# Small TensorE products of a RetNet/Mamba-2/MoE step issued in pairs on different parts of the array

**Trace summary.** One profiled execution on the slowest core, in us unless ns is written; L12 is line 12 of the kernel. 1 busy time (PEld: TensorE's weight loads), 2 busy tenths in 40 slices (PEclk: granted clock), 3 DMA queues, 4 the chain that ended last, 5 costly groups with the idle time before them and its releaser, 6 DMA issues.

```text
span 2575.9 us, 21146 instructions
## 1 busy us (share of the span) xinstructions
PE 2254.0 (88%) x7874; PEld 1319.2 (51%) x7874; DVE 1129.0 (44%) x1701; ACT 395.0 (15%) x861; POOL 186.4 (7%) x208
## 2 busy tenths in 40 slices
PE   6699989899998499999479998989999957999981
PEld 5455745377764244444156575554777423444430
DVE  3166977554432222222234778765434232222223
ACT  2121233210002001011111122331000210101011
POOL 2201022100000100000100101211000010000001
PEclk9899999899999699999789999988999978999995
DMA  9804110122110588998461131002121126999973
GB/s 292 265 1 119 66 35 0 54 80 100 66 66 33 196 299 314 320 321 308 150 211 34 53 98 68 1 21 66 49 98 66 66 101 225 320 320 319 316 247 136
DMA packets 224554, 379.81 MB, mean 147 GB/s; under 512 B 67558, under 2 KB 87014, under 8 KB 224460
## 3 DMA queue, kind: packets, MB, share of 16 engines
q1 hardware_dynamic: 209996, 326.13, 37.2%
q0 software_dynamic: 9856, 35.66, 4.3%
q10 hardware_dynamic: 4608, 16.78, 1.6%
HBM read 319.29 MB, written 59.26 MB: 147 GB/s over the span
## 4 chain that ended last, share of the span: by engine, by line
PE 48%; issue 18%; PEld 11%; DVE 10%; SPq 4%; DMA 3%; ACT 2%; POOL 1%; PEldq 1%; POOLq 0%; DVEq 0%; ACTq 0%
PE psum L582 20%; PE psum L593 14%; PEld psum L918 7%; PEld psum L932 3%; DVE arena L1401 3%; PE psum L760 2%; DVE arena L1391 2%; PE psum L572 1%; PE psum L918 1%; PE psum L746 1%; SPq L428 1%; PE psum L777 1%; SPq L436 1%; PE psum L798 1%; PEld psum L906 1%
## 5 line engine op out<-in xcount | busy, mean ns | idle before, releaser
L582 PE MATMUL psum<-arena,ring 128*128 128x288 f32 x2944 | 733.9, 412 | 2.6 <-issue 1.1
L582 PEld LDWEIGHTS psum<-arena,ring 128*128 128x128 f32 x2944 | 564.6, 193 | 169.9 <-issue 13.6
L918 PE MATMUL psum<-ring,arena 128*128 128x512 f32 x1024 | 452.9, 601 | 3.3 <-DVE arena L1645 2.8
L593 PE MATMUL psum<-ring,arena 128*128 128x512 f32 (+1 forms) x960 | 421.8, 595 | 2.5 <-DVE arena L1520 2.5
L918 PEld LDWEIGHTS psum<-ring,arena 128*128 128x128 f32 x1024 | 194.8, 193 | 240.7 <-issue 237.1
L593 PEld LDWEIGHTS psum<-ring,arena 128*128 128x128 f32 (+1 forms) x960 | 170.3, 180 | 231.7 <-issue 231.7
L932 PE MATMUL psum<-ring,arena 128*128 128x512 f32 x512 | 228.2, 599 | 19.2 <-DMA ring<-in_w_e_down 18.7
L1630 DVE TENSOR_SCALAR arena<-arena 128x512 f32<-128x512 f32 x32 | 13.6, 426 | 497.6 <-ACT arena L1154 497.6
L572 PE MATMUL psum<-const,arena 128*128 128x128 f32 (+4 forms) x512 | 75.6, 298 | 113.5 <-DVE arena L1246 64.6
L932 PEld LDWEIGHTS psum<-ring,arena 128*128 128x128 f32 x512 | 96.0, 193 | 130.1 <-issue 130.1
L572 PEld LDWEIGHTS psum<-const,arena 128*128 128x128 f32 (+4 forms) x512 | 61.6, 154 | 141.7 <-DVE arena L1246 65.5
(11 more groups left out here) (258 smaller groups left out, 1848.4 us busy)
## 6 DMA issues: line engine op xcount, KB each, us to landing
ring<-in_w_e_gate SPq DMA_DIRECT2D x32, 2048.0 KB, 9.4
ring<-in_w_e_up SPq DMA_DIRECT2D x32, 2048.0 KB, 9.4
ring<-in_w_e_down SPq DMA_DIRECT2D x32, 2048.0 KB, 11.4
ring<-in_w_in SPq DMA_DIRECT2D x24, 2048.0 KB, 7.9
arena<-slot_in SPq DMA_DIRECT2D x32, 512.0 KB, 10.1
slot_out<-arena ACTq DMA_DIRECT2D x32, 512.0 KB, 8.6
slot_in<-zero POOLq DMA_DIRECT2D x24, 512.0 KB, 11.7
ring<-in_w_ssd_out SPq DMA_DIRECT2D x4, 2048.0 KB, 7.6
```

The lines of the kernel that those rows point to most:

```text
L582: last = W.matmul(b.ap[:, 0:HALF], w[:, k, cc * P:cc * P + P], rhs[:, k, half * HALF:(half + 1) * HALF], start=(k == 0), stop=(k == lhs_k ...
L593: last = W.matmul(b.ap[0:rows(t), :], src[:, k, tok(t)], win(name)[:, k, :], start=(k == 0), stop=(k == KD - 1))
L918: last = W.matmul(bk[which], xsT[:, s, k, :], w[:, k, :], start=(k == 0), stop=(k == KD - 1))
```

**Starting point.**

- time, median of 3 runs: 2582.28 us (2576.71 to 2586.11)
- span of the profiled execution: 2575.9 us
- TensorE matmul (PE) busy: 2254.0 us (88%), 7874 instructions
- TensorE weight load (PEld) busy: 1319.2 us (51%)
- VectorE (DVE) busy: 1129.0 us (44%)
- ScalarE (ACT) busy: 395.0 us (15%)
- GpSimd (POOL) busy: 186.4 us (7%)
- mean granted TensorE clock: 0.930 of full speed
- chain that ended last: PE 48%, issue 18%, PEld 11%, DVE 10%

**Computes.**

```python
def retention(q, k, v, s0):
    ...
    def step(s, inp):
        qc, kc, vc = inp
        sc = jnp.einsum('bnhd,bmhd->bhnm', qc, kc) * dmat
        o = jnp.einsum('bhnm,bmhv->bnhv', sc, vc) + jnp.einsum('bnhd,bhdv->bnhv', qc, s) * q_dec
        s = chunk_dec * s + jnp.einsum('bmhd,bmhv->bhdv', kc * k_dec, vc)
        return s, o
    ...

def ssd(x, dt, bm, cm, a, s0):
    ...
    def step(s, inp):
        xc, dtc, bc, cc = inp
        cum = jnp.cumsum(dtc * a, axis=1)
        seg = cum[:, :, None] - cum[:, None, :]
        lmat = jnp.exp(jnp.where(mask, seg, -jnp.inf))
        cb = jnp.einsum('bngk,bmgk->bnmg', cc, bc)
        w = lmat * cb[..., None] * dtc[:, None]
        y = jnp.einsum('bnmgr,bmgrp->bngrp', w, xc)
        y = y + jnp.exp(cum)[..., None] * jnp.einsum('bngk,bgrpk->bngrp', cc, s)
        wend = jnp.exp(cum[:, -1:] - cum) * dtc
        s = jnp.exp(cum[:, -1])[..., None, None] * s + jnp.einsum('bmgr,bmgrp,bmgk->bgrpk', wend, xc, bc)
        return s, y
    ...

def layer(...):                       # float32, D_MODEL = 1024, 2 layers
    h = rmsnorm(x, ln1_g)
    proj = h @ w_in                   # 1024 x 6416: q, k, v, rg, z, xbc, dt, two gates
    ...
    o, s_ret_new = retention(q, k, v, s_ret)            # 4 heads of 128
    ret_y = (silu(rg) * groupnorm(o)) @ w_ret_out
    xbc = silu(causal_conv4(xbc))
    y, s_ssm_new = ssd(xs, softplus(dt), bm, cm, a, s_ssm)   # 16 heads of 64, 2 groups, state 64
    ssd_y = rmsnorm_per_group((y + d_skip * xs) * silu(z)) @ w_ssd_out
    m = sigmoid(g_ret) * ret_y + sigmoid(g_ssd) * ssd_y
    x = x + m @ w_o
    x = x + hier_moe(rmsnorm(x, ln2_g), ...)   # 16 experts, top 1 group, top 2 experts, D_FF = 512
```

**Modification.**

`sample_pair` replaces two `tmajor` calls for the sample rows (v with rg, z0 with z1, wo0 with wo1): the products of the two alternate slice by slice; the first writes partitions 0 to 63 of its bank, the second partitions 64 to 127 of its own. z1's sample rows are now made at the end of block 3's turn, with z0's. The retention's read of the sample states is split into 32-row halves (sequences 0 to 3 and 4 to 7) that alternate; its update takes rows 0 to 31 of k and v for sequences 0 to 3 and rows 32 to 63 for the others. In the SSD the products for group 0 and group 1 use only the 64 partitions of their own group, with group 0 on partitions 0 to 63 and group 1 on 64 to 127; the sample read is split by 32-row halves as well. The update of the prompt state writes each group's half of the result by itself. The two halves of the step product `dt` alternate and write one bank. ScalarE and VectorE read the results from the partitions where they now lie. The number of products is the same. Whole functions and hunks that only follow the partitions are cut below.

```diff
@@ -83,6 +83,11 @@
 
 def tok(t):
     return slice(P * t, P * t + rows(t))
+
+
+def odd_at(t):
+
+    return 0 if t < SAMPLE else NSAMP
 
 
 def gammas():
@@ -593,6 +598,19 @@
                     last = W.matmul(b.ap[0:rows(t), :], src[:, k, tok(t)], win(name)[:, k, :], start=(k == 0), stop=(k == KD - 1))
                 b.filled(last)
 
+            def sample_pair(names, keys, at, src=None):
+
+                src = hT if src is None else src
+                pair = [banks[i] for i in at]
+                for b, key in zip(pair, keys):
+                    b.acquire(pe, key)
+                for k in range(KD):
+                    for i, name in enumerate(names):
+                        last = W.matmul(pair[i].ap[NSAMP * i:NSAMP * i + NSAMP, :], src[:, k, tok(SAMPLE)], win(name)[:, k, :],
+                                        start=(k == 0), stop=(k == KD - 1))
+                        if k == KD - 1:
+                            pair[i].filled(last)
+
             def done(name):
 
                 W.drain().then_inc(slot_used[ring_slot(name)[0]], 1)
@@ -625,9 +643,11 @@
                     for h in range(H_RET):
                         last = W.matmul(b.ap[0:n, h * n:(h + 1) * n], qk[:, 4 + h, tok(t)], qk[:, h, tok(t)], start=True, stop=True)
                     b.filled(last)
-                    tmajor("v", t, 0, ("v", t))
-                    tmajor("rg", t, 1, ("rg", t))
-                    if t == SAMPLE:
+                    if t < SAMPLE:
+                        tmajor("v", t, 0, ("v", t))
+                        tmajor("rg", t, 1, ("rg", t))
+                    else:
+                        sample_pair(("v", "rg"), (("v", t), ("rg", t)), (0, 1))
                         done("v")
                         done("rg")
                     banks[4].wait_freed(pe, ("scores", t))
@@ -650,9 +670,11 @@
                         signal("natR").wait(pe, "in")
                         for h in range(H_RET):
                             signal("qexp").wait(pe, h)
-                            for q in range(DEC_B):
-                                last = W.matmul(b.ap[0:n, h * DV:(h + 1) * DV], qexp[:, h, q * NSAMP:(q + 1) * NSAMP], natR[:, q, h, :],
-                                                start=(q == 0), stop=(q == DEC_B - 1))
+                            for q in range(4):
+                                for c in range(2):
+                                    at, m = 4 * c + q, slice(32 * c, 32 * c + 32)
+                                    last = W.matmul(b.ap[m, h * DV:(h + 1) * DV], qexp[:, h, at * NSAMP + 32 * c:at * NSAMP + 32 * c + 32],
+                                                    natR[:, at, h, :], start=(q == 0), stop=(q == 3))
                     b.filled(last)
                     banks[2].wait_freed(pe, ("ktok", t))
                     if t < SAMPLE:
@@ -668,18 +690,20 @@
                                 signal("vexp").wait(pe, (h, q))
                                 b = banks[(7, 4)[q]]
                                 b.acquire(pe, ("kvs", h, q))
-                                last = W.matmul(b.ap[:, :], ktok[0:n, t % 2, h * DV:(h + 1) * DV],
-                                                vexp[0:n, 4 * q:4 * q + 4, :].rearrange("p b v -> p (b v)"), start=True, stop=True)
+                                m = slice(32 * q, 32 * q + 32)
+                                last = W.matmul(b.ap[:, :], ktok[m, t % 2, h * DV:(h + 1) * DV],
+                                                vexp[m, 4 * q:4 * q + 4, :].rearrange("p b v -> p (b v)"), start=True, stop=True)
                                 b.filled(last)
                     if t >= 1:
                         turn(3, ("onT", t - 1), [ret_q[0:rows(t - 1), i * P:(i + 1) * P] for i in range(4)], ("gated", t - 1))
                 signal("w_dt").wait(pe, "in")
-                for half in range(2):
-                    b = banks[5 - half]
-                    b.acquire(pe, ("dtT", half))
-                    for k in range(KD):
-                        last = W.matmul(b.ap[0:H_SSD, 0:HALF], w_dt[:, k, :], hT[:, k, half * HALF:(half + 1) * HALF], start=(k == 0), stop=(k == KD - 1))
-                    b.filled(last)
+                b = banks[5]
+                b.acquire(pe, ("dtT",))
+                for k in range(KD):
+                    for half in range(2):
+                        last = W.matmul(b.ap[32 * half:32 * half + H_SSD, 0:HALF], w_dt[:, k, :], hT[:, k, half * HALF:(half + 1) * HALF],
+                                        start=(k == 0), stop=(k == KD - 1))
+                b.filled(last)
                 turn(3, ("onT", SAMPLE), [ret_q[0:NSAMP, i * P:(i + 1) * P] for i in range(4)], ("gated", SAMPLE))
 
                 turn(2, ("scv",), [cvn_in[0:24, i * P:(i + 1) * P] for i in range(NCT)], ("scv_nat", "in"), width=24)
@@ -692,8 +716,7 @@
                         if g == 0:
                             b = banks[3]
                             b.acquire(pe, ("dt",))
-                            for half in range(2):
-                                banks[5 - half].wait_freed(pe, ("dtT", half))
+                            banks[5].wait_freed(pe, ("dtT",))
                             for t in range(NT):
                                 last = W.transpose(b.ap[0:rows(t), t * H_SSD:(t + 1) * H_SSD], dtT[0:H_SSD, tok(t)], C("ident", H_SSD)[:, 0:H_SSD])
                             b.filled(last)
...
@@ -765,24 +786,32 @@
                         if t:
                             banks[7].wait_freed(pe, ("bx", t - 1))
                     for g in range(2):
-                        b = banks[5 + g]
-                        b.acquire(pe, ("yst", t, g))
-                        if t < SAMPLE:
-                            last = W.matmul(b.ap[:, :], conv[:, 9 + g, tok(t)], S_ssm, start=True, stop=True)
-                        else:
-                            for r in (6, 7):
-                                banks[2 + r % 2].wait_freed(pe, ("ssmT", r))
-                            signal("czexp").wait(pe, g)
-                            for q in range(DEC_B):
-                                last = W.matmul(b.ap[0:n, :], czexp[:, g * 512 + q * 64:g * 512 + (q + 1) * 64], ssmT[:, q, :], start=(q == 0), stop=(q == DEC_B - 1))
-                        b.filled(last)
+                        banks[5 + g].acquire(pe, ("yst", t, g))
+                    if t < SAMPLE:
+                        for g in range(2):
+                            m = slice(64 * g, 64 * g + 64)
+                            banks[5 + g].filled(W.matmul(bk[5 + g], conv[m, 9 + g, tok(t)], S_ssm[m], start=True, stop=True))
+                    else:
+                        for r in (6, 7):
+                            banks[2 + r % 2].wait_freed(pe, ("ssmT", r))
+                        signal("czexp").wait(pe, 1)
+                        for q in range(4):
+                            for c in range(2):
+                                for g in range(2):
+                                    m, at = slice(64 * g, 64 * g + 64), 4 * c + q
+                                    col = g * 512 + at * 64 + 32 * c
+                                    last = W.matmul(bk[5 + g][32 * c:32 * c + 32, :], czexp[m, col:col + 32], ssmT[m, at, :],
+                                                    start=(q == 0), stop=(q == 3))
+                                    if q == 3 and c == 1:
+                                        banks[5 + g].filled(last)
                     signal("btz").wait(pe, t)
                     signal("wx").wait(pe, t)
                     if t < SAMPLE:
                         b = banks[7]
                         b.acquire(pe, ("bx", t))
                         for g in range(2):
-                            last = W.matmul(b.ap[:, :], btz[:, g, :], wx[:, g * 512:(g + 1) * 512], start=(g == 0), stop=(g == 1))
+                            m = slice(64 * g, 64 * g + 64)
+                            last = W.matmul(b.ap[m, :], btz[:, g, m], wx[:, g * 512:(g + 1) * 512], start=True, stop=True)
                         b.filled(last)
                     else:
                         b = banks[7]
@@ -797,10 +826,12 @@
                             signal("bexp").wait(pe, c // 4)
                             last = W.matmul(b.ap[:, :], wx[0:n, c * P:(c + 1) * P], bexp[0:n, :], start=True, stop=True)
                             b.filled(last)
-                    if t < SAMPLE:
+                    if t + 1 < SAMPLE:
                         tmajor("z0", t + 1, 0, ("z", t + 1, 0))
-                        if t + 1 == SAMPLE:
-                            done("z0")
+                    if t + 1 == SAMPLE:
+                        sample_pair(("z0", "z1"), (("z", t + 1, 0), ("z", t + 1, 1)), (0, 1))
+                        done("z0")
+                        done("z1")
                     if t == SAMPLE - 1:
                         banks[7].wait_freed(pe, ("bx", t))
```

(40 more changed lines are left out.)

**Predicted.** The prediction took TensorE to set the pace where the change acts. Halving the touched products would save about 92 us at most, of which 70%, some 65 us, would stay: 2517 us, range 2475 to 2592 us.

**After the run.** Faster: a run takes 1.6% less time than it did.

The changed kernel takes 2541.44 us (median of 4 runs, 2535.11 to 2544.15), the kernel before 2581.36 us beside it. The ratio is 0.9835 with a 95% interval of 0.9815 to 0.9855: 1.65% faster, some 40 us. The profiled execution has a span of 2533.2 us, 42.7 us less than before.

What follows compares the result with a forecast made beforehand.

Steps and rivals of the forecast that it cites:

- Streaming sets the cost, and two neighbours overlap: Touched products: cost does not fall with the array part filled; neighbours on different parts overlap two at a time, halving 84.4 to 42 us.
- TensorE sets the pace wherever the products show no idle time before them: Where the change acts: touched products show almost no idle time before them, so TensorE sets the pace; about 92 us at most.
- Halving the SSD's prompt products saves 12 + 8 us: SSD prompt state: two products at a time take the read from 24.2 to 12 us and the update from 16.6 to 8.
- The retention update gains nothing, since it waits for GpSimd: Retention's update: no gain, since it waits for GpSimd's masked values.
- Part of what is saved around the SSD's sample block turns into waiting: SSD sample block: TensorE already waits 5.68 us for ScalarE's copies, so part of its saving becomes waiting for ScalarE and VectorE.
- 70% of 92 us stays: All touched products: of about 92 us saved at most, an estimated 70%, some 65 us, reaches the end.
- Float32 passes might not overlap (2600 us): Touched products keep their cost, about 450 part changes may add a tenth of a pass each; slower by over 0.3%: chance 0.15.

**Why the time fell by 40 us and not by 65.**

The main cause of the gain is that passes on different parts of TensorE's array run side by side when they alternate in program order. The 192 passes of 64 stationary and 512 streamed columns took 84.4 us before and 43.2 us after, at the same length of a pass. With the alternation alone taken out, and the same parts kept, the kernel took 2575.5 us against 2541.44, and 0.17% of the 1.65% was left; those 192 passes then took 74.0 us. (In that kernel the SSD sample read also ran mostly at half the granted clock, so not all of its 34 us are lost overlap.) TensorEngine Tiling (Array Packing) in the Trainium skill, section Key Properties, has it that different tiles can load and multiply in parallel; the traces agree for float32: divided by columns (84.4 to 43.2 us), by rows (2.08 us where the undivided products take 3.73 at the same half clock) and by both (27.9 to 10.3 us).

The largest part of what is missing against the forecast lies at the end of the retention, where VectorE takes over the pace as soon as TensorE gets faster: of 29 us that were priced there 1.3 arrived. With TensorE's savings there taken back, PE was busy 22.6 us longer and the kernel took 2543.05 us, 1.6 us more by the medians and some 8 by the ratios to the kernel before.

The prediction forecast 2517 us in a range of 2475 to 2592; the kernel took 2541.44, inside a range that is 117 us wide. The fall of 40 us is six tenths of the 65 that were forecast. Point by point:

- **Streaming sets the cost, and two neighbours overlap.** Right. The halving that it took for the 64-column products was measured (84.4 to 43.2 us). For the SSD sample read it was too careful: on four parts the sum fell from 27.9 to 10.3 us, which is 2.7 times and not twice, although about half of the passes ran at the half clock.
- **TensorE sets the pace wherever the products show no idle time before them.** This is the step that failed. An idle time of 0.0 says that TensorE is the last to arrive, and not by how much. At the end of the retention a chain of VectorE work ran just behind it: v and rg took 6.8 us less, but the product behind them, which needs VectorE's masked scores, started only 1.2 us sooner (13.6 instead of 14.8 us after the block's start). With v and rg done in 7.09 instead of 13.90 us, TensorE waited 1.20 and 4.67 us for VectorE, and 1.92 us more after the shorter step product; the stretch gained 1.1 us in one layer and 0.2 us in the other, where the prediction had 29 us of saving before its discount (14 for v and rg, 7 for the read, 8 for the step product). Relief of VectorE shows the same: with its reciprocal left out of the retention's gate, the changed kernel took 2529.06 us and the kernel before 2581.46, so the distance rose from 40 to 52.4 us. The read and the step product themselves fell by 4.1 and 4.7 us and not by 7 and 8: behind the wait of 4.67 us the granted clock was 0.50 (1442.5 to 1447 us of the trace), where the same read had run at 1.00 before.
- **Halving the SSD's prompt products saves 12 + 8 us.** Mis-sized: their busy time fell by 7.6 + 2.3 us, and the time by nothing that can be told from the noise (2539.2 us with them as before). The granted clock stands in the way. It falls to 0.50, which is 1.2 GHz, in each of the 8 blocks of the changed kernel; before, 3 of the 8 stayed at 2.4 GHz (1.94 us for four passes where the others took 3.5 to 3.73). One stretch of a block that stayed at the full clock before, and the stretch of the changed kernel behind such a fall (windows; us, PE, PEld, DVE, ACT and POOL busy, then the granted clock, DMA share and GB/s):

```profile
1641.00:1646.00 5.00, 5.00 (x30) 3.71 (x30) 4.93 (x4) 0.00 (x0) 0.00 (x0) 1.00 0.01 3
```

```profile
1619.00:1624.00 5.00, 5.00 (x26) 4.88 (x25) 4.93 (x4) 0.00 (x0) 0.00 (x0) 0.50 0.01 3
```

  Ahead of both lies a wait of 1.77 us for VectorE, and the first of thirty-two short products. Over all kernels that were run, 32 of 32 blocks with divided products ran the pair at the half clock, and 16 of 24 with undivided ones, at least in part; so the falls are more frequent with the division. By which way stays open: in all 8 blocks of the changed kernel the clock falls during the short products, 2.4 to 5.7 us before the divided pair starts, so the load of that pair cannot be what lowers it there.
- **The retention update gains nothing, since it waits for GpSimd.** Right that it gains nothing: 16.7 us busy before, 18.9 after, and its waits for GpSimd rose from 1.3 to 2.8 us.
- **Part of what is saved around the SSD's sample block turns into waiting.** Right: z's sample rows and the read brought 29.7 us in two layers, and 2.5 us of it was given back in the update behind them, where TensorE now waits 1.12 and 1.52 us for VectorE (before, 0.31 and 0.32 us for ScalarE).
- **70% of 92 us stays.** The products that it priced fell by 77.5 us (183.4 to 105.9), PE's busy time by 65.4 and the time by 40. Between the first two lie products that the change leaves alone and that became longer, such as the short ones ahead of the SSD's prompt pairs (41.8 to 45.8 us). The discount was laid over everything alike; in truth z, wo and the SSD read kept nearly all of theirs (14.2 + 12.0 + 15.6 us), and the retention, the step product and the SSD's prompt blocks kept almost none.
- **Float32 passes might not overlap (2600 us).** It did not come about.

**What to carry to other kernels.**

Small products that leave rows or columns of the array idle are worth pairing where the order of issue really alternates between parts. Without alternation only about four passes at each change of part ran beside others: that took a pair with runs of sixteen passes from 13.90 to 12.26 us, and a read with runs of eight from 7.20 to 4.33. Price such a change by the stretch: ask of each how far behind TensorE the next engine is, by following its own chain of work through the stretch, because idle 0.0 does not tell it. Where the granted clock changes from block to block, compare durations at the same clock, or the clock's share is taken for a saving that a pair can bring.

**What the runs showed of the hardware.**

- Four parts (two by rows, two by columns) brought more than two passes at a time: 32 passes of 512 columns in 5.33 and 4.93 us, 160 ns a pass, where one after the other takes 440. The first half or so of these ran at the half clock; the last sixteen of layer 0, at the full clock, take 1.97 us, 123 ns a pass:

```profile
485.32 1.97 PE L803 MATMUL psum<-X,arena 64*32 64x512 f32 x16
```

- The chip looks ahead over the order of issue: with eight slices of one product and then eight of the other, a pair still took 12.26 and not 13.90 us. If each pass began only after all before it had begun, one pass of 434 ns could overlap; 1.64 us did. In the trace three passes of the second product start (198.12, 198.60 and 199.03 us) before the last one of the first does (199.40). TensorE: Matmul & The Clock Gate in the Trainium skill, Part 3 on row and column tiling, has matmuls strictly first in, first out in start and end. This run differs from that in the starts, and in 15 passes in 4 us at the change of part; of the ends it says nothing, since the profile models them.
- A smaller part by itself makes a pass no shorter: the median pass with 64 stationary and 512 streamed columns takes 592 ns in the changed kernel and 593 with one product after the other, and the mean was 594 before.
